# Where the sample's window state is copied to its output in a one-core hybrid decoder step

## The chip, the cores and the metric

The program runs on one core of one Trainium2 chip. The metric is the device time of one execution in microseconds. Five engines have their own instruction streams: TensorE (PE, with its weight loads as PEld), VectorE (DVE), ScalarE (ACT), GpSimd (POOL) and SyncE (SP), which here only issues transfers. The data of all transfers is moved by the core's 16 DMA engines.

## What is computed

One decoder layer for a prompt of 256 rows and a sample group of 8 sequences with 8 rows each, all with 2048 columns. In short:

```
z   = rmsnorm(x) @ w_in                       # 2048 x 6200
y_a = short gated convolution of columns of z
y_b = gated sum of compressed, selected and sliding-window attention
y_c = mLSTM heads (chunked matrix memory)
x   = x + concat(y_a, y_b, y_c) @ w_out
q   = rmsnorm(x) @ peer_wq ; 128 experts a row by top-k over two key sets
x   = x + sum_k g_k * gelu(x . u[e_k]) * v[e_k]
y   = rmsnorm(x)
```

Beside the results the layer returns its new states. One of them is the sample's sliding window: `s_win` is `state_win_kv` (8 sequences, 512 rows, keys and values of 4 heads) moved up by 8 rows, with the 8 new rows of keys and values at its end. The first 504 rows of each sequence are thus a plain copy of an input, 8064 KB in all, that depends on nothing computed.

## The kernel before, in words

The rows are worked in three tiles one after the other: two of 128 prompt rows (t = 0, 1) and one of the 64 sample rows (t = 2). For t = 0 and 1 the first projection streams `w_in` through a ring of four slots of 1 MB (line 568), then its last 56 columns (line 571); the projection of tile 1 also computes the sample's rows, which are kept in DRAM until t = 2. Prompt attention, the conv, the mLSTM heads, the output projection (16 weight parts of 1 MB through the ring, lines 669 and 704) and the expert queries (`peer_wq`, 16 parts, line 704) follow. VectorE then ranks the key scores (`route_pair`, line 1397) and thereby fixes which expert rows are fetched.

Expert rows are gathered by POOL (line 1865), 128 rows of 8 KB at a time, in a fixed order (`gather_order`, line 65), into four buffers, and into eight from the point where the weight ring is free. A "u" gather is used by a dot product on VectorE (line 1303); a "v" gather by a multiply-add on VectorE (line 1306); a few v gathers, marked "p", by TensorE (line 747) with diagonal weights that ScalarE writes. From the end of tile 2's queries the order is p, u, p, u, ... for eight pairs, then the other u rows of tile 2, then all v rows of tiles 1 and 2. These last gathers and their use on VectorE are all that is left of the run. A buffer's next gather waits for the use of the one before it (line 1864).

All transfers but the gathers and a few stores are issued by SP, whose instructions run strictly in order, waits included. The part that matters here, for t = 0: behind the last parts of `w_in` SP issues the subkeys (line 573) and waits until ScalarE has stored the projection's last columns (line 574). It stores the prompt's key and value rows (585, 586), loads the mLSTM gain (643) and the conv weights (644), stores the conv rows to DRAM (648, 650), and waits until these have landed (651), because the shifted rows are read back (655). Only then does it issue the first output weights:

```
sp.dma_start(ext[2 + P * t:2 + P * t + P], u).then_inc(st_u, 16)
sp.wait_ge(st_u, 32 + 16 * t)
...
sp.dma_start(Z[t][:, o:o + 512], ext[P * t + j:P * t + j + P]).then_inc(ld_u, 16)
...
out_weights(0, 12 if t < 2 else 4)
```

On TensorE the first output product (`out_part(0)`, lines 849 to 857) stands in order between the scores of mLSTM head 0 and the transpose of its weights, so it holds up the heads until its weights are there. VectorE waits in head 0 for the gain (line 1368).

For t = 2, behind the last parts of `peer_wq`, SP issues the copy of the 504 rows (line 707), the store of the 8 new rows from DRAM (709), the reload of a prompt tile's sum `x1_rows` (716; the trace calls it x_rows) and the load of the final gain (717). The semaphore `st_out` counts the outputs stored; line 578 waits at the start of t = 2 for the seven that tiles 0 and 1 store before that, and line 722 at the end of the program for all 23.

Of the kernel before, what the change touches and what calls it, by code (L numbers as in the profile page):

```python
# [24 lines left out]
WIN = 512  # L25
# [121 lines left out]
def hybrid_step(nc, at, ncol, const, x_prompt, x_sample, cache_nsa_kv, state_win_kv, state_conv, state_mlstm_C,  # L147
# [8 lines left out]
    with ExitStack() as ctx:  # L156
        def sem(name):
            return ctx.enter_context(nc.semaphore(name))
# [141 lines left out]
        st_kv, st_out = sem("new_kv_stored"), sem("outputs_stored")  # L300
# [66 lines left out]
        def w_part(w, c, part):  # L367

            return w[0].rearrange("(k p) n -> p k n", p=P)[:, KS * part:KS * part + KS, bass.ts(c, WC)]
# [172 lines left out]
        def _(sp):  # L542
# [5 lines left out]
            for t in range(TILES):  # L548
                r = rows(t)
                if t < 2:  # L550
                    if t:

                        sp.wait_ge(v_acc0, 1)
                    sp.dma_start(X[r], x_rows[t]).then_inc(ld_x, 16)
                    if t:
                        sp.dma_start(XS[rows(2)], x_rows[2]).then_inc(ld_xs, 16)

                        sp.wait_ge(v_cd, 1)
                    else:
                        with nc.allow_non_contiguous_dma(reason="vectors laid along partitions"):  # L560
                            sp.dma_start(G1T, norm1_g[0].rearrange("(k p) -> p k", p=P)).then_inc(ld_small, 16)
                            sp.dma_start(G2T, norm2_g[0].rearrange("(k p) -> p k", p=P)).then_inc(ld_small, 16)

                    for i in range(NFULL):
                        for s in range(NSLOT):
                            if i:
                                sp.wait_ge(w_used, W0[t] + i * NSLOT + s - 3)
                            sp.dma_start(RING[:, s], w_part(w_in, Z_ORDER[i], s)).then_inc(w_slot[s], 16)

                    sp.wait_ge(w_used, W0[t] + 4 * NFULL - 3)  # L570
                    sp.dma_start(TAILW, w_in[0].rearrange("(k p) n -> p k n", p=P)[:, :, NFULL * WC:]).then_inc(w_tail, 16)
                    if t == 0:
                        sp.dma_start(SK, peer_subkeys[0].rearrange("h c n d -> n (h c) d")).then_inc(ld_sk, 16)
                    sp.wait_ge(a_z, 13 * t + 17)
                else:

                    sp.wait_ge(v_c, MH)
                    sp.wait_ge(st_out, 16 * 7)
                    sp.wait_ge(st_z, 16 * 13)
                    sp.dma_start(Z[2][r], z_rows).then_inc(ld_z, 16)  # L580
                    sp.wait_ge(ld_z, 16)
# [122 lines left out]
                        sp.dma_start(RING[:, n % 4], part).then_inc(w_slot[n % 4], 16)  # L704
                if t == 2:

                    sp.dma_start(s_win[0].rearrange("b w a h d -> b w (a h d)")[:, 0:WIN - 8],
                                 state_win_kv[0].rearrange("b w a h d -> b w (a h d)")[:, 8:WIN]).then_inc(st_out, 16)
                    sp.dma_start(s_win[0].rearrange("b w a h d -> b w (a h d)")[:, WIN - 8:WIN],
                                 new_kv.rearrange("(b s) n -> b s n", s=8)[:, :, 1024:1536]).then_inc(st_out, 16)  # L710
                if t == 1:
# [1186 lines left out]
```

## Time and profile before

| what | value |
|---|---|
| median of 3 runs | 2806.63 us (2804.26 to 2808.48) |
| profiled execution, span from the first to the last instruction | 2808.6 us |
| PE, DVE, POOL busy | 1603.8, 1950.1, 1101.7 us |
| moved by DMA | 990.94 MB, mean 353 GB/s |
| of it gathers (software queue) | 671.13 MB |
| of it the queues of SP and ACT | 317.30 MB |

The page gives the profiled execution's span and no other time for it; the span is at the upper end of the three runs. Busy time is a mean over stages with different limits: TensorE's lies in the first three quarters of the run, while in the last quarter only gathers and VectorE are at work. The time of a transfer does not show in the issuing engine's busy time; it is read from the DMA share of a window, from the median time from issue to landing, and from who waited for it.

### The profile page before, as it was taken

The page shows a single profiled execution, that of the slowest core. Times are in us where ns is not written, and L with a number is a line of the kernel's source. Part 1 is how long each engine was busy: PE and PEld are TensorE (multiplying, and loading weights), DVE is VectorE, ACT ScalarE, POOL GpSimd, SP SyncE. Part 2 cuts the span into 40 slices and gives each one's busy share as a digit, 9 for nine tenths or more (in the row PEclk, how much of TensorE's full clock was granted, in tenths as well). Part 3 has the DMA queues.
Part 4 walks back from the last instruction along what each step waited for, and adds up shares of the span by engine and source line. Part 5 has one row for each costly group of instructions (what it writes and reads, how often), then busy time and mean ns, then how long its engine had stood idle before and what let it go on. Part 6 is the DMA issues. An engine that isn't in the chain of part 4 may idle for free.

```text
span 2808.6 us, 19789 instructions
## 1 busy us (share of the span) xinstructions
PE 1603.8 (57%) x6033; PEld 910.3 (32%) x6033; DVE 1950.1 (69%) x2704; ACT 276.1 (10%) x592; POOL 1101.7 (39%) x644
## 2 busy tenths in 40 slices
PE   7996858688999664986676776355495000000000
PEld 3453652223444334755555555111132000000000
DVE  0223187664787565587787778786656999999998
ACT  1021110000121101111121211000110000000000
POOL 0000003222455132133343434123304878888885
PEclk9998988899999777998888888667698555555555
DMA  8776759997999889999999998879989999999997
GB/s 280 254 223 208 256 175 403 414 411 276 353 407 389 304 330 376 320 377 390 393 407 382 408 402 348 279 287 343 376 321 368 422 420 403 422 422 422 422 422 298
DMA packets 263189, 990.94 MB, mean 353 GB/s; under 512 B 31153, under 2 KB 56438, under 8 KB 179272
## 3 DMA queue, kind: packets, MB, share of 16 engines
q0 software_dynamic: 92160, 671.13, 58.8%
q1 hardware_dynamic: 169912, 317.30, 32.4%
q10 hardware_dynamic: 1040, 1.59, 0.2%
q8 instruction: 35, 0.57, 0.1%
q14 instruction: 42, 0.34, 0.0%
HBM read 978.63 MB, written 19.77 MB: 355 GB/s over the span
## 4 chain that ended last, share of the span: by engine, by line
PE 38%; DMA 23%; POOL 16%; DVE 11%; issue 5%; SPq 5%; ACT 1%; DVEq 0%; POOLq 0%; ACTq 0%
POOL arena L1865 16%; PE ps L787 15%; DMA arena<-in_peer_v_dram,arena 8%; DMA arena<-in_cache_nsa_kv_dram 5%; DMA arena<-in_w_in_dram 5%; PE ps L855 4%; PE ps L1014 3%; PE ps L390 3%; DVE arena L1306 3%; PE ps L747 2%; SPq L594 2%; PE ps L393 2%; SPq L595 2%; DMA arena<-in_peer_u_dram,arena 2%; DMA arena<-in_peer_wq_dram 1%
## 5 line engine op out<-in xcount | busy, mean ns | idle before, releaser
L1865 POOL DMA_INDIRECT arena<-in_peer_u_dram,arena x320 | 507.2, 1585 | 1095.1 <-DVE arena L1303 636.0
L1303 DVE CUSTOM_DVE_ANT_0 arena<-arena 128x2048 bf16<-128x2048 f32 x320 | 733.4, 2292 | 186.9 <-DMA arena<-in_peer_u_dram,arena 171.3
L1865 POOL DMA_INDIRECT arena<-in_peer_v_dram,arena x320 | 594.3, 1857 | 581.7 <-DVE arena L1306 201.8
L1306 DVE SCALAR_TENSOR_TENSOR arena<-arena 128x2048 f32<-128x2048 f32 x260 | 611.4, 2351 | 88.7 <-DMA arena<-in_peer_v_dram,arena 52.0
L787 PE MATMUL ps<-arena 128*128 128x512 f32 (+3 forms) x1248 | 554.0, 598 | 62.2 <-DMA arena<-in_w_in_dram 42.5
L787 PEld LDWEIGHTS ps<-arena 128*128 128x128 f32 (+1 forms) x1248 | 210.6, 184 | 376.3 <-issue 352.5
L855 PE MATMUL ps<-arena 128*128 128x512 f32 (+1 forms) x384 | 197.7, 673 | 36.9 <-DMA arena<-in_w_out_dram 36.6
L747 PE MATMUL ps<-arena 128*128 128x512 f32 x288 | 140.4, 639 | 49.5 <-DMA arena<-in_peer_v_dram,arena 47.7
L390 PE MATMUL ps<-arena 128*128 128x128 f32 x512 | 76.0, 323 | 88.7 <-DMA arena<-in_cache_nsa_kv_dram 88.7
L855 PEld LDWEIGHTS ps<-arena 128*128 128x128 f32 (+1 forms) x384 | 74.0, 198 | 147.1 <-issue 145.8
L1014 PEld LDWEIGHTS ps<-arena 128*128 128x128 f32 x1024 | 118.0, 195 | 4.2 <-issue 4.2
L1014 PE MATMUL ps<-arena 128*128 128x128 f32 x1024 | 118.4, 277 | 0.2 <-DMA arena<-in_peer_wq_dram 0.2
L1389 DVE MAX8 arena<-arena 128x8 f32<-128x128 f32 (+3 forms) x144 | 38.9, 323 | 97.5 <-ACT arena L1240 96.1
L390 PEld LDWEIGHTS ps<-arena 128*128 128x128 f32 x512 | 74.5, 237 | 91.6 <-DMA arena<-in_cache_nsa_kv_dram 91.6
L747 PEld LDWEIGHTS ps<-arena 128*128 128x128 f32 x288 | 56.5, 204 | 122.8 <-issue 67.4
L1464 DVE COPY arena<-ps 64x256 f32<-64x256 f32 (+1 forms) x24 | 9.1, 378 | 121.6 <-PE ps L807 120.9
L735 PE MATMUL ps<-arena 128*128 128x128 f32 (+1 forms) x96 | 17.4, 368 | 107.8 <-ACT arena L1229 73.7
L1322 DVE SCALAR_TENSOR_TENSOR arena<-arena 128x1024 f32<-128x1024 f32 x48 | 61.6, 1283 | 2.3
L464 PE MATMUL ps<-arena 128*128 128x256 f32 x256 | 59.2, 379 | 0.0
L421 PE MATMUL ps<-arena 128*128 128x512 f32 x128 | 59.0, 593 | 0.0
L1556 DVE TENSOR_TENSOR arena<-ps,arena 128x256 f32<-128x256 f32 x16 | 6.8, 425 | 74.8 <-PE ps L537 74.7
L990 PE MATMUL ps<-arena 128*64 128x512 f32 x128 | 58.2, 605 | 0.0
(337 smaller groups left out, 1610.8 us busy)
## 6 DMA issues: line engine op xcount, KB each, us to landing
arena<-in_w_in_dram SPq DMA_DIRECT2D x96, 1024.0 KB, 5.6
arena<-in_w_out_dram SPq DMA_DIRECT2D x48, 1024.0 KB, 7.5
arena<-in_peer_wq_dram SPq DMA_DIRECT2D x48, 1024.0 KB, 6.6
arena<-in_cache_nsa_kv_dram SPq DMA_DIRECT2D x128, 384.0 KB
arena<-in_cache_nsa_kv_dram SPq DMA_DIRECT2D x128, 128.0 KB
arena<-in_state_win_kv_dram SPq DMA_DIRECT2D x32, 256.0 KB, 21.5
out_s_win_dram<-in_state_win_kv_dram SPq DMA_DIRECT2D x1, 8064.0 KB
arena<-in_peer_u_dram,arena POOLq DMA_INDIRECT x320, 10.3
```

What stands on the lines that cost most here:

```text
L390: nc.tensor.matmul(ps[:, 6, hp * 128:hp * 128 + 128], PAGES[g][:, hp * 128:hp * 128 + 128], comp[:, 120 - 8 * g:248 - 8 * g], start=(g == ...
L421: last = nc.tensor.matmul(ps[:, g, :], QB[:, hp], (PTB, KTG)[g % 2][:, hp], start=(hp == 0), stop=(hp == 1))
L464: last = nc.tensor.matmul(ps[:, 7, 256:512], PTB[:, n % 2, q * 128:q * 128 + 128], PAGES[(n - 3) * 4 + q][:, 768:1024], start=False, stop= ...
L747: last = nc.tensor.matmul(ps[:, bank + j, :], DIAG[:, x % NDIAG], BUF[SLOT[p]][:, j * WC:j * WC + WC], start=(x in PE_AT), stop=(x + 1 in ...
L787: last = nc.tensor.matmul(ps[0:m, bank, 0:n], lhs[:, k, 0:m], w, start=(k == 0), stop=(k == KT - 1))
L855: last = nc.tensor.matmul(ps[0:r, 4 + c, :], XT[:, KS * Y_ORDER[i] + j, 0:r], RING[:, c, j, :], start=(i == 0 and j == 0), stop=(i == 3 an ...
L990: last = nc.tensor.matmul(ps[0:64, 4 + c % 2, :], XT[:, KS * s + k, 0:64], RING[:, s, k, :], start=(s == 0 and k == 0), stop=(s == 3 and k ...
L1014: last = nc.tensor.matmul(ps[:, 4 + c % 2, j * P:j * P + r], RING[:, s, k, j * P:j * P + P], XT[:, KS * s + k, 0:r], start=(s == 0 and j = ...
L1303: nc.vector.tensor_tensor_reduce(out=PROD, in0=rows_in, in1=H[t], scale=1.0, scalar=0.0, op0=ALU.mult, op1=ALU.add, accum_out=DOTS[:, c:c ...
L1306: nc.vector.scalar_tensor_tensor(out=ACC[t], in0=rows_in, scalar=GG[:, t, c:c + 1], in1=ACC[t], op0=ALU.mult, op1=ALU.add).then_inc(g_used, 1)
L1322: ins = nc.vector.scalar_tensor_tensor(out=ACC[t][:, half], in0=BUF[SLOT[p]][:, half], scalar=GG[:, t, c:c + 1], in1=ACC[t][:, half], op0= ...
L1865: nc.gpsimd.indirect_dma_start(BUF[SLOT[p]], None, tables[kind], bass.IndirectOffsetOnAxis(EIDX[:, t, c:c + 1].bitcast(U32), 0)).then_inc( ...
```

## The change

The copy of the 504 old rows is issued in the first tile, directly behind the subkeys, and no longer in the third. The store of the 8 new rows stays where it was. As one more output is stored before the third tile, the count for which line 578 waits goes from 7 to 8.

```diff
--- before.py
+++ after.py
@@ -571,11 +571,13 @@
                     sp.dma_start(TAILW, w_in[0].rearrange("(k p) n -> p k n", p=P)[:, :, NFULL * WC:]).then_inc(w_tail, 16)
                     if t == 0:
                         sp.dma_start(SK, peer_subkeys[0].rearrange("h c n d -> n (h c) d")).then_inc(ld_sk, 16)
+                        sp.dma_start(s_win[0].rearrange("b w a h d -> b w (a h d)")[:, 0:WIN - 8],
+                                     state_win_kv[0].rearrange("b w a h d -> b w (a h d)")[:, 8:WIN]).then_inc(st_out, 16)
                     sp.wait_ge(a_z, 13 * t + 17)
                 else:
 
                     sp.wait_ge(v_c, MH)
-                    sp.wait_ge(st_out, 16 * 7)
+                    sp.wait_ge(st_out, 16 * 8)
                     sp.wait_ge(st_z, 16 * 13)
                     sp.dma_start(Z[2][r], z_rows).then_inc(ld_z, 16)
                     sp.wait_ge(ld_z, 16)
@@ -704,8 +706,6 @@
                         sp.dma_start(RING[:, n % 4], part).then_inc(w_slot[n % 4], 16)
                 if t == 2:
 
-                    sp.dma_start(s_win[0].rearrange("b w a h d -> b w (a h d)")[:, 0:WIN - 8],
-                                 state_win_kv[0].rearrange("b w a h d -> b w (a h d)")[:, 8:WIN]).then_inc(st_out, 16)
                     sp.dma_start(s_win[0].rearrange("b w a h d -> b w (a h d)")[:, WIN - 8:WIN],
                                  new_kv.rearrange("(b s) n -> b s n", s=8)[:, :, 1024:1536]).then_inc(st_out, 16)
                 if t == 1:
```

## Rows read from the trace of the kernel before

**Rows 1.** the page's slices (70.2 us each): DMA busy tenths and rate

```profile
DMA  8776759997999889999999998879989999999997
GB/s 280 254 223 208 256 175 403 414 411 276 353 407 389 304 330 376 320 377 390 393 407 382 408 402 348 279 287 343 376 321 368 422 420 403 422 422 422 422 422 298
```

**Rows 2.** windows of the last stage (busy us; then PEclk, DMA share, GB/s)

```profile
2116.00:2118.00 2.00, 0.79 (x2) 0.00 (x0) 1.90 (x7) 1.16 (x2) 0.94 (x1) 1.00 0.50 218
2400.00:2500.00 100.00, 0.00 (x0) 0.00 (x0) 95.44 (x41) 0.00 (x0) 87.60 (x41) 0.50 1.01 422
```

**Rows 3.** timeline of VectorE, last stage (start us, us, ..., idle before)

```profile
2131.09 2.29 DVE L1303 CUSTOM_DVE_ANT_0 arena<-arena 128x2048 bf16<-128x2048 f32 x1
...
2137.47 2.29 DVE L1303 CUSTOM_DVE_ANT_0 arena<-arena 128x2048 bf16<-128x2048 f32 x1 [4.08 <-DMA arena<-in_peer_u_dram,arena]
...
2152.40 2.29 DVE L1303 CUSTOM_DVE_ANT_0 arena<-arena 128x2048 bf16<-128x2048 f32 x1 [2.69 <-DMA arena<-in_peer_u_dram,arena]
...
2169.79 2.29 DVE L1303 CUSTOM_DVE_ANT_0 arena<-arena 128x2048 bf16<-128x2048 f32 x1 [0.19 <-DMA arena<-in_peer_u_dram,arena]
```

**Rows 4.** chain of waits in the last stage (start us, us, what)

```profile
2082.57 28.78 DMA arena<-in_peer_v_dram,arena
```

**Rows 5.** timeline of SP's DMA issues around the first projection's end

```profile
206.59 1.27 SPq L573 DMA_DIRECT2D arena<-in_peer_subkeys_dram  x1
221.38 0.37 SPq L585 DMA_DIRECT2D out_p_rows_dram<-arena  x1
...
223.01 0.34 SPq L643 DMA_DIRECT2D arena<-in_mlstm_norm_g_dram  x1
...
230.74 0.80 SPq L655 DMA_DIRECT2D arena<-conv_ext  x2
```

**Rows 6.** windows around the first projection's end (columns as in rows 2)

```profile
212.00:214.00 2.00, 2.00 (x6) 0.81 (x5) 0.00 (x0) 0.00 (x0) 0.00 (x0) 1.00 0.38 102
214.00:216.00 2.00, 2.00 (x6) 0.95 (x5) 0.00 (x0) 0.00 (x0) 0.00 (x0) 1.00 0.00 0
222.00:224.00 2.00, 1.38 (x13) 1.14 (x11) 1.18 (x5) 1.92 (x5) 0.00 (x0) 1.00 0.88 348
230.00:240.00 10.00, 0.00 (x0) 0.01 (x1) 4.06 (x4) 0.00 (x0) 0.00 (x0) 0.50 0.81 294
```

**Rows 7.** chain of waits behind the first projection

```profile
224.25 6.47 DMA conv_ext<-arena
...
231.57 8.31 DMA arena<-in_w_out_dram
```

**Rows 8.** timeline of SP's DMA issues in the last stage

```profile
2074.39 0.78 SPq L707 DMA_DIRECT2D out_s_win_dram<-in_state_win_kv_dram  x1
...
2076.05 0.45 SPq L716 DMA_DIRECT2D arena<-x_rows  x1
```

**Rows 9.** DMA issues of the whole run (count, KB each, median us to landing)

```profile
out_s_win_dram<-in_state_win_kv_dram SPq DMA_DIRECT2D x1, 8064.0 KB
arena<-in_peer_u_dram,arena POOLq DMA_INDIRECT x320, 10.3
...
arena<-in_norm_g_dram SPq DMA_DIRECT2D x3, 1024.0 KB, 7.0
...
arena<-x_rows SPq DMA_DIRECT2D x1, 1024.0 KB, 55.1
```

**Rows 10.** timeline of VectorE in head 0 of the first tile

```profile
229.25 0.43 DVE L1369 TENSOR_SCALAR arena<-arena 128x512 f32<-128x512 f32 x1
...
233.83 0.29 DVE L1676 SCALAR_TENSOR_TENSOR arena<-ps,arena 128x128 f32<-128x128 f32 x1
```

**Rows 11.** SP's waits over the whole run (us in total, times, longest)

```profile
SPq L568 <- DVE arena L1809: 48.7, 1, 48.7
```

**Rows 12.** timeline of POOL's gather issues in the last stage

```profile
2107.74 0.94 POOL L1865 DMA_INDIRECT arena<-in_peer_v_dram,arena  x1 [8.44 <-PE ps L747]
...
2133.66 0.94 POOL L1865 DMA_INDIRECT arena<-in_peer_u_dram,arena  x1 [2.50 <-DVE arena L1303]
```

## The prediction

> **What bounds the kernel now.** I read the page's slices first. From the 32nd of its 40 slices (2176 us) the DMA row shows nines up to the last slice and the bytes moved stand at 403 to 422 GB/s: the last 600 us are one long run of expert gathers [rows 1]. A window inside it shows the DMA share at 1.01 and VectorE busy 95.44 of 100 us [rows 2], so the DMA engines set the pace there and VectorE follows closely. A gathered row tile is 128 rows of 8 KB, 1.05 MB, and at 422 GB/s takes 2.48 us. Every byte taken out of this stretch is worth its time, but only while gathers stand ready to use it.
>
> So the question in the last stage is when that run reaches its pace. VectorE's timeline answers it: the first of tile 2's dot products (u0) starts at 2131.09, directly behind the routing and the zeroing of X, not behind a gather; u1 then waits 4.08 us for its rows, u4 starts at 2152.40 and u8 at 2169.79 [rows 3]. The chain of waits names a gather of 28.78 us from 2082.57 [rows 4], under the copy, but it holds TensorE's row steps; VectorE was busy with routing until 2131 whatever that gather did.
>
> Then the place to which the copy goes. SP issues the subkeys at 206.59, waits for the projection's last bank, issues the two stores of prompt rows from 221.38, the mLSTM gain at 223.01, and reaches line 655 at 230.74 [rows 5]. The DMA engines fall idle at about 213 and show a share of 0.00 in the four windows of 2 us from 214 to 222, of which the first stands there [rows 6]. That hole is what the copy can have free: 8 to 9 us. What follows it is on the path: the chain runs through the conv rows' store to DRAM (6.47 us from 224.25), SP's wait for that store at line 651, and the first output weights (8.31 us from 231.57), for which TensorE sits idle until 240 [rows 7].
>
> **The change part by part.** Removed: one DMA issue at 2074.39 [rows 8], 0.78 us of SP, which nobody waits for. Added: the same issue after the subkeys, at about 207.9; SP then waits for the bank until 221 anyhow, so the issue costs nothing. The count at line 578 goes from 7 to 8 outputs; that line belongs to the third tile, and two whole tiles lie between it and the copy, so this wait is unchanged. No instruction is added.
>
> *What the copy does to its queue.* It is 8064 KB, 8.26 MB [rows 9]. Its rate is not the full one: in a window of the last stage in which it was nearly alone, the share was 0.50 and the rate 218 GB/s [rows 2]. I read that as half of the engines, each with a long run of the copy. At 218 GB/s it takes 37.9 us. The loads issued behind it on the same queue bear this out: the reload of x1, issued 1.7 us after the copy [rows 8], landed after 55.1 us, where a load of the same 1024 KB elsewhere lands after 7.0 [rows 9]. A transfer behind the copy therefore waits for it on the engines that they share, and a load over 128 partitions shares all of those.
>
> *Delay in tile 0.* The queue is empty of subkeys at about 213 [rows 6], so the copy runs from 213 to 251. Behind it stand, in order, the two prompt stores, the gain, the conv weights, the zeros and the conv rows. Before, this work took from 222 (the DMA's restart) to 230.74, 8.7 us; the last store alone took 6.47 [rows 5 to 7]. I take 8.0, nearer the whole batch, since all of it is queued by then. SP passes line 651 at 259 instead of 230.7: 28.3 us late. The output weights still need their 8.31 us, since SP issues them only after that wait, and TensorE starts them at 268 instead of 240. VectorE also waits for the gain in head 0: it starts line 1369 at 229.25 and ends its multiply at 234 [rows 10]; now the gain lands at about 255 and VectorE is through at 260, still before TensorE's 268, so this adds nothing. TensorE's 12 us of idle time become 40; its granted clock is already 0.50 (1.2 GHz) in that wait [rows 6], so the restart costs what it cost.
>
> Bounds: from below 25.6 (copy from 212, 37.9 us, 6.47 us behind it). From above, the 56.8 us from the copy's issue to the landing of x1 [rows 8, 9] include gathers that competed; with a copy of 50 us and the whole 9.4 us from 221.38 to 230.74, 41.7. I take 28.3 because in the new place no gather is in flight.
>
> *Is the delay given back?* I find nothing ahead in time that runs independently of tile 0. SP starts tile 1's weights only after tile 0's last routing, and waited 48.7 us for it [rows 11]; the gathers need the routes, the second x load needs tile 0's sum. So 28.3 us move everything up to the last stage.
>
> *Gain in the last stage.* Without the copy gathers land in about 10.3 us [rows 9]. The buffers limit what this can be used for: the gather before u1 leaves POOL only when a row step of TensorE frees its buffer, and u4's, issued at 2133.66, waited for VectorE's use of u0 [rows 12]. In the times of before, without the delay, u0 still starts at 2131.1, as routing does not change. Then u1, u2, u3 have landed and run back to back to 2140.4 (2.29 us each and a little between); u4's gather still leaves at 2133.5 and lands 10.3 us later, at 2143.8, with the engines nearly idle until then. From there gathers come at 2.48 us; three rows for TensorE stand between u4 and u7 in the order, so u8 is the seventh gather behind u4 and comes at 2161.2. Before, u8 ran at 2169.79 [rows 3]: 8.6 us earlier. Past u8 both kernels run at the engines' pace, so this stays to the end.
>
> Bounds: from below 4.1 us, the first wait of VectorE [rows 3]; from above the copy's whole transfer, 8.26 MB at 422 GB/s, 19.6 us. I take 8.6, since the buffers keep the engines from using the rest before 2133.
>
> **Sum.** The profiled execution's span is 2808.6 us; the page gives no other time of its own. 2808.6 + 28.3 - 8.6 = 2828.3. The median of the runs is 2.0 us (0.07%) below that span, so against it 2826. About 0.2%, 5.6 us, is what a measurement of this kernel can tell from no change.
>
> **The rivals.** *All of the bytes come back.* If the last stage gains the full 19.6 us, the net is 8.7 us slower, 2815. For it: the stage is bound by the engines [rows 1, 2]. Against it: the copy ran while VectorE was still routing and slots were full. 0.07.
>
> *The copy runs on all engines in its new place.* Alone it might take 19.6 us at 422 GB/s, end at 232.6, and hold line 651 by 9.9 us; less 8.6 that is 1.3 slower, 2808, no change. For it: gathers were in flight all through the old place, so one window of 2 us is thin evidence of how the copy spreads. Against it: 218 GB/s at share 0.50 in that window [rows 2] is just half of the engines' pace. 0.07. The Trainium skill (DMA: Bandwidth & Descriptors, section "Why a DMA increments its semaphore by 16 and not by 1") says that a transfer uses as many engines as divide the slowest dimension of both sides, at most 16: eight for these eight samples. By its table of about 27 GiB/s an engine the copy would take an estimated 35.6 us, and the sum 2824. The trace agrees with the half, and no run here shows the rule itself.
>
> *Later transfers pass the copy: faster.* If the stores and the conv rows do not stand behind the copy, because packets of different transfers alternate on an engine, line 651 is late by less than 8.6 us and the kernel gains; with no delay at all 2798. It decides at line 651, from a delay of 8.6 us down. For it: the gathers, on another queue, did pass the copy, though at 28.78 us in place of 10.3 [rows 4, 9]. Against it: x1's reload, on the copy's own queue, did not pass in 55.1 us [rows 9]. 0.06. The Trainium skill (the same page, section "Rules for kernel authors") advises to issue a transfer early and to wait for it late, and by that alone the copy would be hidden, since its own count is read only in the third tile. The trace speaks against that here, because it is the others on the queue that are waited for.
>
> **How the numbers follow.** My forecast has 0.80, with 2826. The bounds paired at their worst give 25.6 - 19.6 = 6.0 to 41.7 - 4.1 = 37.6 over the median, 2813 to 2844; both extremes at once are unlikely, so I take 2814 to 2838, which holds the first rival and most of the forecast's own bounds. Faster 0.06 (the last rival), same 0.07 (the second), slower 0.87 (forecast and first rival).
>
> **What would show it.** In the changed profile: the hole at 214 to 222 filled at about half share until about 251; SP's wait for the conv store at some 35 us in place of 6; the first out-projection product at about 268; SP's issues from there to 2074 all some 28 us later; x1's reload landing in under 10 us; u0 to u3 back to back, and u8 30 us behind u0 in place of 38.7. If line 655 is issued before 240, or the stretch from 268 to u0 is not merely shifted, my reading is wrong; if u8 is 20 us nearer to u0, the gain is the first rival's.

## The result

The change makes the kernel slower, by little: the median of eight runs is 2828.59 us against 2807.56, and the ratio is 1.0061 with a 95% interval of 1.0044 to 1.0077, that is 12 to 22 us. The forecast was 2826 against a median of 2806.6, 0.7%.

The chain of waits of the changed kernel behind the first projection (start, us, what), which answers to [rows 7]:

```profile
226.44 32.56 DMA conv_ext<-arena
...
259.87 7.61 DMA arena<-in_w_out_dram
...
267.61 5.19 PE ps L855 x8
```

SP's issues at both ends of the stretch, which answer to [rows 5]:

```profile
208.80 1.21 SPq L573 DMA_DIRECT2D arena<-in_peer_subkeys_dram  x1
...
259.01 0.80 SPq L657 DMA_DIRECT2D arena<-conv_ext  x2
```

The conv rows' store lands 32.56 us after its issue, where it took 6.47. SP passes its wait at 259.01, the output weights still need 7.61 us, and TensorE's first output product starts at 267.61 in place of 240.02. SP's waits over the whole run name the same place, once:

```profile
SPq L657 <- DMA conv_ext<-arena: 32.2, 1, 32.2
```

The windows around it, in two answers (busy us of PE, PEld, DVE, ACT, POOL; then PEclk, DMA share, GB/s), to be read beside [rows 6]:

```profile
214.00:216.00 2.00, 2.00 (x6) 0.95 (x5) 0.00 (x0) 0.00 (x0) 0.00 (x0) 1.00 1.10 389
...
218.00:222.00 4.00, 4.00 (x27) 3.04 (x26) 0.00 (x0) 0.59 (x1) 0.00 (x0) 1.00 0.34 145
...
224.00:230.00 6.00, 2.49 (x20) 2.19 (x19) 2.33 (x10) 5.16 (x9) 0.00 (x0) 0.98 1.05 381
...
240.00:250.00 10.00, 0.00 (x0) 0.00 (x0) 0.00 (x0) 0.00 (x0) 0.00 (x0) 0.50 0.48 206
```

```profile
250.00:251.00 1.00, 0.00 (x0) 0.00 (x0) 0.00 (x0) 0.00 (x0) 0.00 (x0) 0.50 0.89 387
...
252.00:253.00 1.00, 0.00 (x0) 0.00 (x0) 0.00 (x0) 0.00 (x0) 0.00 (x0) 0.50 0.00 0
...
254.00:255.00 1.00, 0.00 (x0) 0.00 (x0) 0.00 (x0) 0.00 (x0) 0.00 (x0) 0.50 0.50 197
...
257.00:258.00 1.00, 0.00 (x0) 0.00 (x0) 0.97 (x1) 0.00 (x0) 0.00 (x0) 0.50 0.46 184
```

The hole is filled, but at a share of 0.34 to 0.5. From 224 to 230 the share is 1.05: the other half of the engines works off its part of the stores and loads beside the copy. Then it is done, and from 240 to 250 the copy alone holds a share of 0.48 at 206 GB/s. The single microseconds are to be read with care: shares far above 0.5 beside 0.00 show that a window counts a transfer where it starts. The copy's last pieces start by 252, nothing starts between 252 and 253, and what follows until 258 is the loaded half's part of the same stores and loads, again at about half share. TensorE, at 0.00 and a granted clock of 0.50, waits for that second half.

The trace also holds every single transfer with its size, and these say the same without windows. The copy is 128 pieces of 64,512 bytes, in the median 2.38 us each; the first starts at 214.8 and the last ends at 253.5, 38.8 us. Of the 128 rows of 4096 bytes of the first prompt store, 64 start between 224.5 and 225.7, and the other 64 only from 253.0 on.

In the last stage the reverse is seen. VectorE's timeline there (start, us, instruction, idle before), which answers to [rows 3], and the landing of x1's reload, which answers to [rows 9]:

```profile
2157.14 2.29 DVE L1303 CUSTOM_DVE_ANT_0 arena<-arena 128x2048 bf16<-128x2048 f32 x1
...
2159.47 2.29 DVE L1303 CUSTOM_DVE_ANT_0 arena<-arena 128x2048 bf16<-128x2048 f32 x1
...
2167.30 2.29 DVE L1303 CUSTOM_DVE_ANT_0 arena<-arena 128x2048 bf16<-128x2048 f32 x1 [0.87 <-DMA arena<-in_peer_u_dram,arena]
...
2186.02 2.29 DVE L1303 CUSTOM_DVE_ANT_0 arena<-arena 128x2048 bf16<-128x2048 f32 x1 [0.20 <-DMA arena<-in_peer_u_dram,arena]
```

```profile
arena<-x_rows SPq DMA_DIRECT2D x1, 1024.0 KB, 7.7
```

u1 follows u0 without a wait, u4 starts 10.2 us behind u0 in place of 21.3, u8 28.9 in place of 38.7. The reload lands after 7.7 us in place of 55.1.

### The profile page after: what moved, and what is told of

The parts are those of the page before. It is cut to its first block, busy times and chain, and to the rows that moved or that the text cites. A ratio compares the mean times of both kernels' runs of the same rounds, so it can differ in the third digit from the quotient of the medians.

```text
span 2823.3 us, 19789 instructions
## 1 busy us (share of the span) xinstructions
PE 1595.6 (57%) x6033; PEld 906.9 (32%) x6033; DVE 1949.9 (69%) x2704; ACT 276.3 (10%) x592; POOL 1106.0 (39%) x644
## 4 chain that ended last, share of the span: by engine, by line
PE 36%; DMA 22%; POOL 18%; DVE 12%; issue 6%; SPq 5%; ACT 1%; DVEq 0%; POOLq 0%; ACTq 0%
POOL arena L1865 18%; PE ps L787 13%; DMA arena<-in_peer_v_dram,arena 5%; DMA arena<-in_cache_nsa_kv_dram 5%; DMA arena<-in_w_in_dram 5%; PE ps L855 4%; PE ps L390 3%; PE ps L1014 3%; DVE arena L1306 3%; SPq L596 2%; PE ps L393 2%; PE ps L747 2%; DMA conv_ext<-arena 2%; DMA arena<-in_peer_u_dram,arena 2%; SPq L597 2%
## 5 line engine op out<-in xcount | busy, mean ns | idle before, releaser
L787 PE MATMUL ps<-arena 128*128 128x512 f32 (+3 forms) x1248 | 547.6, 591 | 60.5 <-DMA arena<-in_w_in_dram 40.8
L464 PE MATMUL ps<-arena 128*128 128x256 f32 x256 | 59.2, 379 | 0.0
L393 PE MATMUL ps<-arena 128*128 128x256 f32 x256 | 56.6, 379 | 0.0
## 6 DMA issues: line engine op xcount, KB each, us to landing
arena<-in_peer_u_dram,arena POOLq DMA_INDIRECT x320, 10.3
```

Of the source, the lines that this page charges most:

```text
L393: last = nc.tensor.matmul(ps[:, 6, 256:512], comp[:, 120 - 8 * g:248 - 8 * g], PAGES[g][:, 256:512], start=(g == 0), stop=(g == NPAGE - 1))
L464: last = nc.tensor.matmul(ps[:, 7, 256:512], PTB[:, n % 2, q * 128:q * 128 + 128], PAGES[(n - 3) * 4 + q][:, 768:1024], start=False, stop= ...
L787: last = nc.tensor.matmul(ps[0:m, bank, 0:n], lhs[:, k, 0:m], w, start=(k == 0), stop=(k == KT - 1))
```

## The experiments

Every kernel's profile can be cut at two marks: the start of the first output product of tile 0, and the start of u0. The three lengths below (us) are the start of that product, the time from it to u0, and the time from u0 to the end of the span; they are read from the timelines of TensorE and VectorE of each run and add up to its span. The last column lies within the first length: it is the time from SP's issue of the subkeys to its read-back of the conv rows (line 655 of the kernel before).

| kernel | start to first product | to u0 | u0 to end | span | subkeys to read-back |
|---|---|---|---|---|---|
| before | 240.0 | 1891.1 | 677.5 | 2808.6 | 24.15 |
| changed | 267.6 | 1889.5 | 666.2 | 2823.3 | 50.21 |
| e1, no copy | 241.6 | 1895.7 | 666.0 | 2803.3 | 24.15 |
| e2, copied at both places | 265.3 | 1895.7 | 677.0 | 2838.0 | 50.34 |
| e3, changed, 16 pieces | 252.5 | 1888.6 | 666.0 | 2807.1 | 37.00 |
| e4, 16 pieces, in tile 1's gap | 242.4 | 1889.9 | 665.9 | 2798.2 | 24.14 |
| e5, changed, ScalarE's queue | 269.9 | 1889.1 | 666.0 | 2824.9 | 50.08 |
| e6, one piece, in tile 1's gap | 243.1 | 1889.9 | 666.1 | 2799.0 | 24.13 |
| e7, 16 pieces, old place | 239.5 | 1889.5 | 666.0 | 2795.0 | 24.13 |

The middle differs by up to 7 us from profile to profile, in both directions and without regard to the delay ahead of it. The start differs by 3.6 us among the five kernels without a delay (239.5 to 243.1), mostly because the projection ahead of it does not always end at the same time; the last column is free of that and gives the delay best. It and the time from u0 to the end carry the argument. "Pieces" are those of each sequence, as the program names them: in the trace the copy is 128 pieces of 64,512 bytes in the old form and in the new one, and only their spread over the engines differs.

Ratios below are to the kernel before. In the edits `s_win[0]...` and `state_win_kv[0]...` shorten the access patterns of the change, and the counts of `st_out`, which follow the number of stores, are left out. e1, e2 and e7 are set against the kernel before, e3 to e6 against the changed kernel.

**e1: the gain alone.** The copy is left out.

```diff
-                    sp.dma_start(s_win[0]...[:, 0:WIN - 8], state_win_kv[0]...[:, 8:WIN]).then_inc(st_out, 16)
```

> The copy of the 504 old rows is left out altogether (that part of the output stays unwritten), all else as in the kernel before. This is the gain of the last stage alone. My theory (buffers limit the gain): 8 to 11 us under the kernel before, about 2797; u0 at about 2131, u8 some 29 us behind it. Rival, all of the copy's bytes come back: 19.6 us, about 2788, u8 under 20 us behind u0. Rival, the last stage gains nothing and the change's loss is a smaller delay: within 4 us of the kernel before.

Measured: 0.9955 (0.9941 to 0.9969), 8.7 to 16.6 us less. VectorE's timeline of this run:

```profile
2137.27 2.29 DVE L1301 CUSTOM_DVE_ANT_0 arena<-arena 128x2048 bf16<-128x2048 f32 x1
...
2139.60 2.29 DVE L1301 CUSTOM_DVE_ANT_0 arena<-arena 128x2048 bf16<-128x2048 f32 x1
...
2165.51 2.29 DVE L1301 CUSTOM_DVE_ANT_0 arena<-arena 128x2048 bf16<-128x2048 f32 x1 [0.19 <-DMA arena<-in_peer_u_dram,arena]
```

u8 is 28.2 us behind u0, and u0 to end is 666.0 in place of 677.5. The changed kernel's 666.2 is thus all that can be had there: it gets the whole gain. The gain is neither nil nor the 19.6 us of the copy's bytes.

**e2: the delay alone.** The copy is issued in tile 0 and once more at its old place.

```diff
+                        sp.dma_start(s_win[0]...[:, 0:WIN - 8], state_win_kv[0]...[:, 8:WIN]).then_inc(st_out, 16)
...
                     sp.dma_start(s_win[0]...[:, 0:WIN - 8], state_win_kv[0]...[:, 8:WIN]).then_inc(st_out, 16)
```

> The copy is issued twice: in the first tile as in the changed kernel, and again at its old place. This is the delay of tile 0 alone. My theory: 26 to 29 us over the kernel before, about 2835, with the conv store landing 32 to 33 us after its issue and the last stage as before (u8 38 to 39 us behind u0). Rival, the delay is partly given back before the last stage: 15 to 20 us over, with the loss of shift to be seen between the first output product and u0.

Measured: 1.0072 (1.0047 to 1.0096), 13 to 27 us more. The chain of this run behind the first projection, and its VectorE timeline in the last stage:

```profile
223.74 32.67 DMA conv_ext<-arena
...
265.29 5.06 PE ps L857 x8
```

```profile
2161.01 2.29 DVE L1305 CUSTOM_DVE_ANT_0 arena<-arena 128x2048 bf16<-128x2048 f32 x1
...
2167.16 2.29 DVE L1305 CUSTOM_DVE_ANT_0 arena<-arena 128x2048 bf16<-128x2048 f32 x1 [3.85 <-DMA arena<-in_peer_u_dram,arena]
...
2199.48 2.29 DVE L1305 CUSTOM_DVE_ANT_0 arena<-arena 128x2048 bf16<-128x2048 f32 x1 [0.19 <-DMA arena<-in_peer_u_dram,arena]
```

Both halves of the reading hold in one run: the store lands after 32.67 us, u1 waits again, u8 is 38.5 us behind u0, and the end takes 677.0 us. The timed runs alone (13 to 27 us) don't tell my 26 to 29 from the rival's 15 to 20. The profile does so in part: SP's read-back, counted from the subkeys, is 26.2 us late and the first product 25, and from there to u0 it took 4.6 us longer than the kernel before, not less. The timed runs of two other kernels settle it: the changed kernel and e1 have the same last stage (666.2 and 666.0 us) and differ by the copy in tile 0 alone. Their medians, 2828.59 and 2799.35, lie 29 us apart, and the slowest run of e1 (2805.09) is 15.9 us under the fastest of the changed kernel (2821.01); for the means, 28.2 us apart, I estimate an interval of 25 to 32. The two were timed in different rounds, in which the kernel before stood at 2807.56 and 2810.78, so the rounds don't explain it. The rival's 15 to 20 us falls, and with it that any large part of the delay is given back.

**e3: the same bytes at the same place, on all engines.** The changed kernel, with each sequence's run cut into 16 pieces of 16128 elements and the pieces outermost.

```diff
-sp.dma_start(s_win[0]...[:, 0:WIN - 8], state_win_kv[0]...[:, 8:WIN]).then_inc(st_out, 16)
+sp.dma_start(s_win[0].rearrange("b w a h d -> b (w a h d)")[:, 0:(WIN - 8) * 512].rearrange("b (x n) -> x b n", x=16),
+             state_win_kv[0].rearrange("b w a h d -> b (w a h d)")[:, 8 * 512:WIN * 512].rearrange("b (x n) -> x b n", x=16)).then_inc(st_out, 16)
```

> The changed kernel, but the copy is cut into 16 pieces a sequence with the pieces as the outer dimension, so that all engines take part. My theory (half of the engines held the queue): the copy takes about 20 us, DMA share about 1.0 and rate about 420 GB/s from 214 to 232, the conv store lands 13 to 15 us after its issue, delay 9 to 11 us, less 8 to 11 of gain: 2804 to 2810, level with the kernel before. Rival, what counts is the bytes put ahead of the conv store, however they spread: as slow as the changed kernel, 2822 to 2830.

Measured: 0.9998 (0.9984 to 1.0013). Windows of this run (columns as above) and its chain:

```profile
214.00:222.00 8.00, 7.70 (x44) 5.42 (x43) 0.01 (x1) 1.01 (x3) 0.00 (x0) 1.00 1.07 387
...
230.00:240.00 10.00, 0.00 (x0) 0.00 (x0) 0.00 (x0) 0.10 (x2) 0.00 (x0) 0.50 0.98 310
```

```profile
224.59 19.36 DMA conv_ext<-arena
...
252.52 5.34 PE ps L855 x8
```

The engines are full (1.07) where they stood half idle. The store lands 19.36 us after its issue; I had 13 to 15, since the copy does not keep 420 GB/s on all engines: its pieces run from 212.8 to 237.6, 24.7 us for 8.26 MB, that is 334 GB/s. The read-back is 12.9 us late in place of 26.1, the first product 12.5 in place of 27.6, and the last stage's gain of 11.5 pays for it. So the same bytes at the same place cost half: what counts is how long the most loaded engines hold the transfers behind the copy, and that depends on the spread.

**e5: is it the order within SP's queue?** The old form of the copy at the same time, but on ScalarE's queue.

```diff
-                        sp.dma_start(s_win[0]...[:, 0:WIN - 8], state_win_kv[0]...[:, 8:WIN]).then_inc(st_out, 16)
...
                     if t == 0:
+                        act.dma_start(s_win[0]...[:, 0:WIN - 8], state_win_kv[0]...[:, 8:WIN]).then_inc(st_out, 16)
                     z_out(NFULL - 1)
```

> The copy as in the changed kernel (one piece a sequence), at the same time in tile 0, but issued by ScalarE on its own DMA queue ahead of the projection's last two banks, so that SP's transfers do not stand behind it in one queue. Theory A, the order within SP's queue makes the delay: the conv store lands in under 10 us, no delay, about 2798. Theory B, the engines themselves make it: on the eight engines that carry the copy, SP's rows alternate with pieces of 2.4 us, 16 pieces an engine, while the two prompt stores alone bring 16 rows to each engine; the copy is then through before the conv rows' turn, as in SP's queue: conv store lands 25 to 33 us after its issue, 2818 to 2828.

Measured: 1.0071 (1.0043 to 1.01), as slow as the changed kernel. Its chain:

```profile
226.56 4.56 SPq L643
...
231.16 4.88 SPq L644
...
236.09 4.62 SPq L648
...
240.75 19.46 DMA conv_ext<-arena
...
261.06 8.65 DMA arena<-in_w_out_dram
```

Another queue doesn't help: the read-back of the conv rows is issued at 260.22, against 259.01 in the changed kernel, and counted from the subkeys the two are equal (50.08 and 50.21 us). That is theory B's outcome, and the single transfers show its alternation: between 218 and 224, 21 rows of 2048 bytes of SP's queue start beside 21 pieces of the copy, one for one. But it is not quite theory B's way: SP's issues of the gain, the conv weights and the zeros each took 4.6 to 4.9 us, where they take 0.33 to 0.45 in the kernel before, and the store, issued some 14 us later for that, then landed after 19.46 us. It is shown that a queue of their own does not free SP's transfers of the copy. Why the issues themselves slow down is open, and so is what the delay would be if they did not.

**e4 and e6: a place where nobody waits.** The copy goes behind the load of the sample rows in tile 1, ahead of SP's wait for tile 0's routing, in 16 pieces (e4) and in one (e6).

```diff
                         sp.dma_start(XS[rows(2)], x_rows[2]).then_inc(ld_xs, 16)
+                        sp.dma_start(s_win[0]..., state_win_kv[0]...).then_inc(st_out, 16)
...
                         sp.wait_ge(v_cd, 1)
...
-                        sp.dma_start(s_win[0]...[:, 0:WIN - 8], state_win_kv[0]...[:, 8:WIN]).then_inc(st_out, 16)
```

> The same copy in 16 pieces, issued in tile 1 behind the load of the sample rows, where SP waits for tile 0's routing and the DMA share is 0.00 to 0.01 from 390 to 420. My theory: nothing waits for it there, so the delay is nil and the gain of the last stage stays: 8 to 11 us under the kernel before, about 2797, equal to the run without the copy. Rival, the copy costs its engine time wherever it stands (it meets the four gathers and the weights of tile 1): 2805 or more.

> The copy in its old form (half of the engines, 38 us), issued in tile 1 behind the load of the sample rows, ahead of SP's wait for tile 0's routing. My theory: it runs from about 375 to 415, in the stretch where the DMA share is 0.00 to 0.01, ends before tile 1's weights are issued at 420, delays nothing: 8 to 13 us under the kernel before, as the run without the copy. Rival: on half of the engines it outlasts the idle stretch and holds the first weights of tile 1 back by what it is late: up to 2810.

Measured: e4 0.994 (0.9914 to 0.9965), 10 to 24 us less, where I expected 8 to 11; e6 0.9979 (0.9966 to 0.9991), 2.5 to 9.5 us less, where I expected 8 to 13. SP's timeline and a window of e4:

```profile
372.36 0.69 SPq L557 DMA_DIRECT2D out_s_win_dram<-in_state_win_kv_dram  x1
420.99 51.59 SPq L570 DMA_DIRECT2D arena<-in_w_in_dram  x10
```

```profile
390.00:400.00 10.00, 0.00 (x0) 0.00 (x0) 9.59 (x49) 0.00 (x0) 0.00 (x0) 0.64 1.00 342
400.00:410.00 10.00, 2.90 (x14) 2.93 (x15) 9.62 (x42) 4.00 (x2) 0.00 (x0) 0.51 0.88 280
```

Windows of e6, and TensorE's first product of tile 1 in e6 and then in e4 (start, us, instruction, idle before and what ended it):

```profile
390.00:400.00 10.00, 0.00 (x0) 0.00 (x0) 9.52 (x39) 0.00 (x0) 0.00 (x0) 0.50 0.51 222
...
410.00:420.00 10.00, 0.80 (x11) 0.66 (x9) 8.88 (x27) 0.53 (x1) 0.00 (x0) 0.67 0.51 220
```

```profile
432.70 24.09 PE L787 MATMUL ps<-arena 128*128 128x512 f32 x48 [21.90 <-DMA arena<-in_w_in_dram]
```

```profile
427.42 44.76 PE L787 MATMUL ps<-arena 128*128 128x512 f32 x96 [15.90 <-DVE arena L1443]
```

Both keep the 666 us of the last stage and have tile 0 undelayed. e6 was the rival's case in part: at half share the copy is still running at 410 to 420, its last piece ends at 426.0, and the first product of tile 1 waits for its weights and starts 13.3 us after SP issues them at 419.42. In e4 the copy ends at 410.3, and that product starts 6.4 us after the issue of its weights and waits for VectorE. Whether those 7 us last to the end is not settled: e6's profile has caught up by u0, while its timed runs gain less than e4's, with intervals that nearly touch.

**e7: the old place, on all engines.** The kernel before with the 16 pieces of e3.

> The copy stays at its old place in the last stage, but is cut into 16 pieces a sequence over all engines. Theory, the copy hurts there because eight engines hold every gather for 21 us and more while there is spare time before u0: cut so, it is through in 20 to 30 us, u1 to u3 have landed when u0 starts, x1's reload lands after some 25 us in place of 55, 6 to 12 us under the kernel before. Rival, its bytes count in a stage bound by the engines: within 3 us of the kernel before.

Measured: 0.9955 (0.9938 to 0.9971), 8 to 17 us less, as much as without the copy. The issues' landing and VectorE's timeline:

```profile
arena<-x_rows SPq DMA_DIRECT2D x1, 1024.0 KB, 37.6
```

```profile
2128.97 2.29 DVE L1303 CUSTOM_DVE_ANT_0 arena<-arena 128x2048 bf16<-128x2048 f32 x1
...
2131.31 2.29 DVE L1303 CUSTOM_DVE_ANT_0 arena<-arena 128x2048 bf16<-128x2048 f32 x1
...
2157.78 2.29 DVE L1303 CUSTOM_DVE_ANT_0 arena<-arena 128x2048 bf16<-128x2048 f32 x1 [0.18 <-DMA arena<-in_peer_u_dram,arena]
```

The same bytes in the same stage cost nothing once no engine carries 38 us of them: u8 is 28.8 us behind u0. x1's reload, which is used only behind all of tile 2's dot products, lands after 37.6 us, later than the 25 or so that I expected, and that did no harm. The copy need not be moved at all to get the gain. e4 and e7 beat both kernels; their difference is within their intervals.

## Why the prediction was right

**The copy takes half of the engines and 38 us.** Held. After the change it took 38.8 us; where it ran alone its share was 0.48, and the transfers behind it on the loaded half start at 253. e3 shows that the half matters: with all engines the delay at the read-back fell from 26.1 to 12.9 us. The Trainium skill (DMA: Bandwidth & Descriptors, section "Why a DMA increments its semaphore by 16 and not by 1") ties the number of engines to the slowest dimension of both sides; these runs agree, with 0.48 for the eight sequences outermost and 1.07 for 16 pieces outermost.

**What stands behind it waits.** Held, with SP at the read-back (line 655 before, 657 now) at 259.01 (forecast 259) and TensorE at 267.61 (268). That these two agree to the microsecond is luck, for two errors of 2.5 us cancel in them. The copy ended at 253.5 and not at 251; it started at 214.8 and not at 213, since the subkeys were issued at 208.80 in this run and not at 206.59. And the work behind the copy took 5.5 us, from 253.5 to 259.0, and not the 8.0 that I gave it. Free of the late subkeys, the delay term measures 26.1 us at the read-back (e2 26.2) and 25.4 to 25.8 at the first product, from the subkeys' issue, against 28.3. The free half had done its part by then, which may be why the rest took less; that is argued and not shown.

**Nothing gives the delay back.** Held: the middle stage is 1888.6 to 1895.7 us in nine profiles with delays from 0 to 28 us, and its spread doesn't follow them; the runs of the changed kernel are on average 28 us over those of e1, no less than the delay of 26.1.

**The gain is set by the buffers.** Right in mechanism and under-sized: 8.6 us forecast, 9.8 at u8, 11.3 at the end (677.5 to 666.2). The buffers show in POOL's issue of u1's gather, in the kernel before and then in the changed one:

```profile
2117.06 0.94 POOL L1865 DMA_INDIRECT arena<-in_peer_u_dram,arena  x1 [8.38 <-PE ps L747]
```

```profile
2137.39 0.94 POOL L1865 DMA_INDIRECT arena<-in_peer_u_dram,arena  x1 [2.50 <-PE ps L747]
```

It leaves 14.0 us ahead of u0 before and 19.8 after. The prediction set aside the gather of 28.78 us under the copy [rows 4], since VectorE was at its routing anyhow; but the row step of TensorE that waited for it, from 2111.39 to 2116.80, is the one that frees this buffer, so it is on the way to u1.

The step that was off is u4's gather, put at 10.3 us: POOL's issue of it is

```profile
2159.71 2.86 POOL L1865 DMA_INDIRECT arena<-in_peer_u_dram,arena  x1 [14.67 <-DVE arena L1303]
```

and u4 starts at 2167.30, 7.6 us later. The median of 10.3 is one over all 320 u gathers, most of which queue behind others; this one found the engines idle, with a DMA share of 0.00 from 2157 to 2163. Of the 2.7 us won at u4 1.2 are left at u8; another 1.5 come past u8 and I have not traced them to a step. e1 shows that there was no more to gain, so the first rival (19.6 us) is out.

**The sum.** 26.1 - 11.3 gives 15 us by the profiles' terms, where I had 19.7: the delay was put 2.2 us too high and the gain 2.7 too low, and these two errors add up. The timed runs say 12 to 22. So that the median came within 3 us of 2826 is partly luck; by the measured terms it would have been 2821 to 2822. The rival in which later transfers pass the copy fell at the conv store (32.56 us), and e5 shows that a queue of their own would not have freed them either. The rival of a copy on all engines is what e3 does. It comes out level, as priced, but by a delay of 12.9 and a gain of 11.5 us in place of 9.9 and 8.6, and the copy has to be cut for it.

## What to carry to other kernels

A transfer that nobody waits for still costs what the transfers behind it wait: before moving one into an idle stretch, look at what is issued next and who waits for that. Look at the DMA share in a window in which a large copy runs alone, and make the window several times as long as one of its pieces (2.38 us here). A share of 0.5 meant here that half of the engines carried the copy, and transfers over all partitions were held back by that half: the conv store on the same queue for 32.56 us, and a gather on POOL's queue for 28.78, where the median is 10.3. Cutting the copy so that all engines share it made its old place as good as leaving it out.

## What was not expected

On all engines the copy is slower than its spread says. Its pieces are of one size in all runs; on half of the engines one took 2.38 us in the median, on all of them 2.90 in e3 and, with gathers beside it, 2.83 in e7. So the whole copy took 24.7 us in e3 and 25.2 in e7, some 330 GB/s against 422 in the gathers, and 19.6 us, priced by the gathers' rate, were too few; what limits it there was not tried. Windows of 8 or 10 us don't give this rate: in e3 they read 387 and 310 GB/s, because 16 pieces that start together are 1 MB, and a window holds three or four such rounds. And on a second queue the copy made SP's own issues take 4.6 to 4.9 us each in place of 0.33 to 0.45, for which I have no shown cause.
